# Order of ScalarE's work on the first x tiles, and a later issue of the key and value weights

## The edit

The list of the front changes at its start and in its loop: where ScalarE squared tile i + 3 before it finished tile i + 2, it now squares tile i + 2 and finishes it before it goes to the next. The list is shared, but on the other engines only the position of A moves, which SyncE uses for the issue of x tiles 6 and up. Besides, GpSimd waits for the landing of the third x tile (tile 2) before it issues `KV` and `QN`; the memsets behind them in its program come later too.

```diff
-    order += [('A', 0), ('B', 0), ('A', 1), ('B', 1), ('A', 2)]
+    order += [('A', 0), ('B', 0), ('A', 1), ('B', 1)]
     for i in range(16):
-        if i + 3 < 16:
-            order.append(('A', i + 3))
+
         if i + 2 < 16:
-            order.append(('B', i + 2))
+            order += [('A', i + 2), ('B', i + 2)]
...
             pool.affine_select(out=identb[:, :], in_=identb[:, :], pattern=[[1, 128]], compare_op=ALU.is_equal, fill=0.0, base=0, channel_multiplier=-1).then_inc(ident_set, 1)
+
+            w.wait_ge(x_in[2], 16)
             load('KV')
             load('QN')
             for ap in (vall, fv0):
```

## The computation

```python
def rms_norm(x, g):
    y = x * lax.rsqrt(jnp.mean(x * x, axis=-1, keepdims=True) + NORM_EPS)
    return y * g

# x: (8, 2048, 1024) float32, one batch element per core
u = rms_norm(h, norm_mix[i])
parts = jnp.split(u @ w_in[i], IN_OFFSETS, axis=-1)
q_n, kc, vc, ks_, vs_, kw, vw, gate_n, q_f, k_f, v_f, f_l = parts
...
h = h + y @ w_out[i]                                        # merge of the two mixers
h = h + square(relu(rms_norm(h, norm_mlp[i]) @ w_up[i])) @ w_down[i]
return rms_norm(h, norm_final)
```

## The kernel as it stood

| | |
|---|---|
| median of 3 runs | 1168.57 us (1167.9 to 1186.96) |
| profiled execution | 1167.03 us, span of its slowest core 1165.5 us |
| TensorE matmul busy | 1116.5 us (96%) |
| ScalarE busy | 606.9 us (52%) |
| VectorE busy | 620.2 us (53%) |
| TensorE, first four of 40 slices (29.1 us each), busy tenths | 2 8 9 8 |
| ScalarE, the same slices | 4 7 5 5 |
| DMA, the same slices | 9 9 6 3 |

### Its profile

How to read it: one execution, slowest core, us unless ns; L and a number is a source line. 1 busy time by engine, 2 the same in 40 slices (tenths; PEclk the granted TensorE clock), 3 DMA queues, 4 the chain that set the end, 5 groups by cost and what they waited for, 6 DMA issues and landing times.

```text
span 1165.5 us, 25381 instructions; the slowest of 8 cores (1158.8 to 1165.5 us)
## 1 busy us (share of the span) xinstructions
PE 1116.5 (96%) x8607; PEld 603.8 (52%) x8607; DVE 620.2 (53%) x1394; ACT 606.9 (52%) x1248; POOL 72.9 (6%) x136
## 2 busy tenths in 40 slices
PE   2898999999999998999999999999999999999997
PEld 1555666675766666644444444444444444444443
DVE  1565667455534334544343477455656474747477
ACT  4755998998999998932222355311121202030354
POOL 1000232122110000000000000000000000000000
PEclk9999999999999999999999999999999999999999
DMA  9963111121131045082032235812211222212034
GB/s 195 234 137 50 26 28 29 27 41 27 27 56 24 16 81 91 2 289 37 10 64 37 55 70 79 160 37 37 37 37 37 37 37 37 37 37 37 1 127 163
DMA packets 42523, 75.28 MB, mean 65 GB/s; under 512 B 22592, under 2 KB 28480, under 8 KB 38432
## 3 DMA queue, kind: packets, MB, share of 16 engines
q0 software_dynamic: 5184, 34.15, 17.1%
q1 hardware_dynamic: 37216, 39.52, 12.2%
HBM read 89.38 MB, written 8.39 MB: 84 GB/s over the span
## 4 chain that ended last, share of the span: by engine, by line
PE 91%; DMA 3%; issue 2%; DVE 2%; ACT 1%; DVEq 0%; POOL 0%; ACTq 0%; SPq 0%; POOLq 0%
PE bank L822 60%; PE bank L975 13%; PE bank L1019 9%; PE bank L995 7%; DMA RG<-x 2%; PE bank L978 1%; PE bank L1056 1%; DMA prm_s<-prm 0%; ACT RG L1180 0%; ACT RG L1138 0%; PE bank L869 0%; PE bank L832 0%; DVE RG L1439 0%; ACT RG L1147 0%; DVE RG L1320 0%
## 5 line engine op out<-in xcount | busy, mean ns | idle before, releaser
L1180 ACT ACTIVATE RG<-bank 128x512 bf16<-128x512 f32 (+1 forms) x752 | 366.3, 605 | 27.0 <-PE bank L975 15.4
L822 PE MATMUL bank<-uT,arena 128*128 128x512 bf16 x1712 | 377.4, 379 | 0.5 <-DVE uT L1248 0.5
L822 PE MATMUL bank<-arena,RG 128*128 128x512 bf16 x1280 | 277.6, 379 | 0.0
L822 PEld LDWEIGHTS bank<-uT,arena 128*128 128x128 bf16 x1712 | 167.2, 98 | 200.6 <-issue 0.8
L975 PE MATMUL bank<-RG 100*128 100x512 bf16 (+6 forms) x816 | 246.7, 338 | 6.7 <-issue 3.4
L1215 ACT ACTIVATE RG<-bank 128x512 f32<-128x512 f32 x128 | 76.3, 597 | 305.5 <-PE bank L822 302.3
L995 PEld LDWEIGHTS bank<-RG 128*128 128x128 bf16 x2864 | 170.3, 97 | 83.6 <-issue 7.2
L995 PE MATMUL bank<-RG 128*128 128x65 bf16 (+1 forms) x2864 | 209.1, 194 | 3.9 <-DVE RG L1388 1.5
L822 PEld LDWEIGHTS bank<-arena,RG 128*128 128x128 bf16 x1280 | 125.2, 98 | 151.0
L1421 DVE TENSOR_TENSOR RG<-RG,bank 128x512 f32<-128x512 f32 x256 | 174.6, 686 | 47.4 <-PE bank L822 46.8
L1459 DVE TENSOR_TENSOR RG<-RG 128x512 bf16<-128x512 f32 x128 | 88.4, 692 | 131.5 <-ACT RG L1215 131.5
(11 more groups left out here) (115 smaller groups left out, 629.8 us busy)
## 6 DMA issues: line engine op xcount, KB each, us to landing
arena<-wall POOLq DMA_DIRECT2D x30, 1024.0 KB, 10.0
RG<-x SPq DMA_DIRECT2D x32, 512.0 KB, 13.9
out<-RG SPq DMA_DIRECT2D x32, 256.0 KB, 2.1
RG<-RG SPq DMA_DIRECT2D x32, 64.0 KB, 2.0
RG<-identf SPq DMA_DIRECT2D x32, 64.0 KB, 2.0
RG<-c_qx SPq DMA_DIRECT2D x8, 144.0 KB
arena<-wall POOLq DMA_DIRECT2D x4, 256.0 KB, 18.6
RG<-wall POOLq DMA_DIRECT2D x1, 1024.0 KB, 11.6
```

The source lines that it names most:

```text
L822: i = pe.matmul(out=banks[bank][:, 0:cols], lhsT=lhsT(k), rhs=rhs(k), start=k == 0, stop=k == n - 1)
L1180: act.activation(out=PT[t % NPT][:, 0:d['cols']], in_=banks[t % 4][:, 0:d['cols']], func=AF.Exp).then_inc(exped, 1)
```

## Expected

TensorE was taken to set the kernel's end, with only its idle time before 50 us to win while the DMA engines are full; 1.8 + 2.6 = 4.4 us gave 1164.2 us, between 1159.5 and 1169.5.

## Measured

Change in run time: +0.28%.

| | before | after |
|---|---|---|
| median | 1167.89 us (10 runs, 1167.19 to 1188.12) | 1171.41 us (10 runs, 1169.43 to 1173.61) |
| ratio after to before | | 1.0028, 95% interval 1.0019 to 1.0036 |
| profiled execution, span of its slowest core | 1167.03 us, 1165.5 us | 1171.13 us, 1169.6 us |
| TensorE, first four slices | 2 8 9 8 | 3 7 9 8 |
| ScalarE, first four slices | 4 7 5 5 | 6 5 5 4 |

The change makes the kernel slower by about 3.3 us (0.28% of 1167.89).

The account below looks back on a forecast made before the run.

Parts of the forecast that it names:

- TensorE's idle time before 50 us: Front of the kernel: all the change can win, since TensorE is short of tiles until about 30 us.
- The third tile lands near 11 us: Start of the front: tiles 0 to 2 share the engines with TM alone, 3.9 + 5.0 us of work.
- KV lands around 24 us: Front: the first key products start some 6 us before the 30.8 us of the kernel before.
- lands near 36.5 us: QN's landing: 13.8 us of engine time together with KV, at about half share some 25 us from 11 us on.
- the forecast win of 1.8 us: First query product, at 38.3 us before: can come about 1.8 us earlier; TensorE waits in order for it.
- the hole between 45 and 50 us: TensorE's idle 2.56 us there, which tiles that ScalarE finished early should fill; counted as 2.6 us.
- the shift is kept: Later stages should keep the summed win of 4.4 us as a shift.
- tiles 10 to 15 could not matter: They land no earlier, since all bytes before them are the same, and TensorE is full from 50 us.
- QN lands near 43 us: Slower case: x tiles take over half the engines; query product 4.7 us late, about 2 given back, time 1171.5 us.

## Looking back

### Why the prediction was wrong

The forecast was 1164.2 us, faster by 4.4 us; measured were 1171.41 against 1167.89 us, slower by 0.28%, beyond the upper end of 1169.5.

**The main cause.** KV, the weights of the key and value products, and QN, those of the query products, are held until the third x tile has landed, and so QN lands at about 41 us instead of 35. TensorE, which takes its products in order, then stands idle for 4.3 to 6.5 us on every core (5.96 us on the slowest) and restarts at half the clock (eight matmuls in 3.57 us instead of 1.89). Two kernels that differ in nothing but that hold show its price: with the new order of ScalarE and the last x tile issued ahead of the constants, the kernel takes 1.0035 of the time before with the hold and 0.9971 without it. The difference, 0.0064 of 1168 us, is 7.5 us. That TensorE's wait is the price, and not the later transfers as such, a third kernel shows: with the hold kept, the last tile put first, and the query products put so late in TensorE's order that QN has landed by then, it takes 0.9975.

**A second cost lay under the first, and the forecast saw nothing of it.** The list that the change reorders for ScalarE is also SyncE's list of transfers. With the square of the last tile one step later in it, SyncE issues that tile behind most of the attention's constants, at 63.85 instead of before 53.02 us. With ScalarE's order alone, and no hold, ScalarE waited 5.3 to 8.8 us for this tile and TensorE 3.2 to 6.7 us for ScalarE, and the kernel took 1.0024 of the time before; with nothing else changed than the constants one step later, 0.9971. That is 0.0053 of 1168 us, 6.2 us. In the whole change the two do not add: TensorE, held up until 41 us, comes to the last tile when it has landed (ScalarE waited at most 0.9 us for it on any core). So taking away either alone gave little or nothing (1.0024 without the hold, 1.0014 with the query products put later, 1.0035 with the last tile put first), and taking away both gave 0.9971 and 0.9975.

Point by point:

- *No bytes and no work are removed, and TensorE's idle time before 50 us is what can be won.* Right: the queues moved 4.78 and 8.87 MB up to 62 us both before and after.
- *The third tile lands near 11 us, since the first three share the DMA engines with TM, the block of weights issued first, alone.* This is the step that failed. The tile landed at 14.36 us, and GpSimd, which waits for it, issued the weights at 14.90 us. Six tiles are issued at the start, not three, and they share the engines with each other: up to 15 us SyncE's queue had moved 2.57 MB, 0.13 of it the parameters, so 2.44 MB, or 4.7 tiles of 0.52 MB. The hold therefore lasted about 4 us longer than the sum had it.
- *KV lands around 24 us, and the first key products start some 6 us earlier.* The start was right, 24.23 instead of 30.80 us, but it needed only the first of KV's four pieces. By their issues and flights the pieces landed at about 23.6, 26.6, 30.5 and 33.1 us, and TensorE waited 0.77, 1.67 and 0.70 us for the later three. These waits were not in the sum either.
- *QN, together with KV, then needs some 25 us beside the x tiles and lands near 36.5 us.* The 25 us were nearly right, the start was not: from the first issue of KV at 14.90 us to the landing of QN at 40.97 us it took 26.1 us. As TensorE takes the products in order, the forecast win of 1.8 us became a wait that made the first query product 2.8 us later than before (41.11 against 38.3 us).
- *The low clock* was not in the forecast at all; from 40 to 45 us the granted clock was 0.50. By the rows, the eight query matmuls cost 1.7 us more for it (3.57 less 1.89), and the eight transposes behind them 0.45 us (1.06 against 0.61).
- *Tiles finished early fill the hole between 45 and 50 us, worth 2.6 us, and the shift is kept.* In the changed kernel TensorE is 4.78 us busy there instead of 2.44, but it reaches these tiles later: the transpose that waited 1.85 us for ScalarE at 49.76 us before comes at 52.70 us without a wait. Without the hold, and with the last tile put first, the kernel did win 3.4 us (0.9971 of the time before), but mostly not there: the hole stayed, with the same wait of 1.85 us at 46.10 us on the slowest core, and as a mean over the cores TensorE was idle for 1.9 us from 40 to 50 us, against 2.7 before. Most of the win shows in its idle time from 10 to 30 us, 9.0 instead of 11.5 us; where the rest lies is not shown. That it is near the 4.4 us of the forecast is luck. That the later stages keep a shift was right, for the loss as for the win. The forecast also had TensorE full from 50 us on, so that tiles 10 to 15 could not matter; with TensorE ahead, the last tile did.
- *It ends slower, at 1171.5 us, if QN lands near 43 us.* That is what came, in time and nearly in the landing, but not for the reason given there, so the agreement is luck: the x tiles did not take more than half of the engines. From 17 to 41 us SyncE's queue took 36.4% of them and GpSimd's 66.0%, the start of a weight block for the compression among it. QN was late because it started late. The terms given there, 4.7 us late and about 2 given back, add up to 1171.3 us rather than 1171.5.

Two of the four runs meant to test the first explanation, that the wait for QN is the whole loss, contradicted it, and that is how the second cost was found. The order alone was expected to be no slower than before, and the later query products to bring the loss back; both stayed slower (1.0024 and 1.0014) and showed a new wait at 75 to 80 us in place of the old one at 35 to 41 us. That the weight block for the compression, issued at 25.9 us, took the engines from QN was tested too: with that block issued at 43.08 us, TensorE still waited 6.36 us and the kernel took 1.0032.

### What to carry to other kernels

A transfer held back "until the first tiles have landed" can wait for much of what is in flight beside them, and not for those tiles' own bytes alone (here 4.7 tiles' worth had moved when the third was in); work out the hold from all that is issued, and ask which product in an in-order engine's list reads the held data first. Where one list gives several engines their order, an edit made for one engine also moves the others' transfers: read the list once for each engine. And when both halves of a change are as slow as the whole, look for two waits that cover each other, and take both away before judging either.

### What the runs showed of the hardware

- With KV and QN not under way the second x tile came hardly sooner, but the third did: the second was squared at 12.79 us after the change and at 13.46 us before (13.5 and 13.6 us as means over the cores), and the third had landed at 14.36 us, where before ScalarE waited for it until 18.46 us. SyncE's queue moved 2.57 MB up to 15 us, 4.7 tiles' worth beside the parameters, against 1.46 MB before. So later tiles were on their way along with the third: behind the second tile (4.69 us of waiting for it) the third to the sixth followed with no wait of ScalarE at all. The Trainium skill, "DMA: Bandwidth & Descriptors", section "Issuing engines are not separate DMA queues", says that transfers of all issuing engines run on the same 16 DMA engines and interleave. The traces agree as far as two queues go: from 17 to 41 us GpSimd's took 66.0% and SyncE's 36.4% of the engines' time.
- A wait of TensorE of some 6 to 7 us cost more than its length in both places: behind 5.96 us of idling the clock was 0.50 from 40 to 45 us, and with the order alone, behind 6.67 us, it was 0.56 from 75 to 80 us. Once both waits were gone, these two stretches ran at 1.00 on all cores.
- The granted clock of a stretch does not show every slow matmul: after the change the eight transposes at 16.01 us, behind a wait of 6.75 us, took 1.01 us and those at 21.93 us 0.61 us, though the clock reads 1.00 from 15 to 20 us. Why is not shown here.
